# Reordering the border between projection and attention, and the head of the feed-forward, of a hybrid attention layer

### What is the reference?

```python
D_MODEL, SEQ, FOX_HEADS, FOX_HD = 1024, 2048, 8, 64
MLA_HEADS, MLA_NOPE, MLA_ROPE, MLA_V, Q_LORA, KV_LORA, D_FF = 8, 64, 32, 64, 256, 128, 4096
h = _rmsnorm(x, g_mix)
p = jnp.einsum('bsd,dc->bsc', h, w_in)
fq, fk, fv, f_logit, q_lat, kv_lat, k_rope_raw = jnp.split(p, IN_SPLITS, axis=-1)
logcum = jnp.cumsum(jax.nn.log_sigmoid(f_logit + b_f), axis=1)
# group A: softmax(fq fk^T / sqrt(64) + logcum_q - logcum_k, causal) fv
cq = jnp.einsum('bsr,rc->bsc', _rmsnorm(q_lat, g_q), w_q_up)       # nope and rotary part per head
ckv = jnp.einsum('bsr,rc->bsc', _rmsnorm(kv_lat, g_kv), w_kv_up)   # k_nope and v per head
# group B: softmax over [k_nope, rope(k_rope)] / sqrt(96), causal by chunks of 64, times v
x = x + jnp.einsum('bsc,cd->bsd', o, w_o)
u = jnp.einsum('bsd,df->bsf', _rmsnorm(x, g_mlp), w_ff1)
x = x + jnp.einsum('bsf,fd->bsd', jnp.square(jax.nn.relu(u)), w_ff2)
return _rmsnorm(x, g_final)
```

### Which lines change?

In the last block, both value halves stand ahead of the last keys: the order on TensorE is latents, front of the first value half, transpose of the misc columns of block 7, the rest of that half, the second half, two rotary products, keys, two rotary products. Before it was latents, transpose, first half, front of the second half, keys, four rotary and four plain products, and the rest of the second half with the maxima between its products. Now the maxima of head 0 stand between and behind the plain query products, and absorbed group 1 stands behind the first scores. VectorE does rotations 0 and 1 ahead of the last turned key. The last 256 columns of head 0's keys and gate sums are loaded from the staging buffers instead of `feat` and `aug`. At the feed-forward head, four more PSUM pieces take transposes 4 to 7, and the first two weight tiles are multiplied in halves of four chunks.

```diff
     def rest_ps(n, t):
-        return banks[5][:, 0, :] if t == 1 and n > 1 else banks[2][:, 1, :]
+        return banks[2][:, 1, :] if t == 0 else banks[3 if n == 1 else 5][:, 0, :]
...
+    def rope_part(r):
+        return (square[:, 0], square[:, 1], lat_sq, gate)[r][2 * ROPE:3 * ROPE]
...
-        read_values(LAST, 0)
-        read_front(LAST, 1)
+        for t in range(2):
+            read_values(LAST, t)
...
-            if r >= 2:
-                dve.wait_ge(rope_added, r - 1)
-            for k, out in enumerate((rope_raw(r), square[2 * ROPE:3 * ROPE, r % 2])):
+            for k, out in enumerate((rope_raw(r), rope_part(r))):
...
         rotate_key(LAST)
+        dve.wait_ge(summed, QTR * BLOCKS)
+        for r in range(2):
+            rotate(r)
         turned_key(LAST)
...
-        dve.wait_ge(summed, QTR * BLOCKS)
-        for r in range(4):
+        for r in range(2, 4):
             rotate(r)
...
-        def values_up_to(n, t, parts):
+        def values_up_to(n, t):
             if n > 1:
-                pe.wait_ge(v_read, 2 * (n - 2) + t + 1)
+                pe.wait_ge(v_read, 2 * (n - 2) + (2 if n == 2 else t + 1))
             for c in range(KC):
                 last = front_part(n, t, c)
             last.then_inc(front_done, 1)
+            if n == LAST and t == 0:
+                turn_misc(n - 1)
...
+        def rotary_up(t):
+            for m in (2 * t, 2 * t + 1):
+                last = query_up(rope_ps[t][:, m % 2, :], 4 + m)
+            last.then_inc(rope_done, 1)
...
             if n == LAST:
-                turn_misc(n - 1)
                 for t in range(2):
-                    values_up_to(n, t, 1 + (t == 0))
+                    values_up_to(n, t)
+                pe.wait_ge(up_landed, 16)
+                pe.wait_ge(q_split, 1)
+                pe.wait_ge(var_done, ORDER["x", LAST] + 1)
+                rotary_up(0)
...
             if n == LAST:
-                pe.wait_ge(up_landed, 16)
-                pe.wait_ge(q_split, 1)
                 pe.wait_ge(var_done, ORDER["lat", LAST] + 1)
-                for t in range(2):
-                    for m in (2 * t, 2 * t + 1):
-                        last = query_up(rope_ps[t][:, m % 2, :], 4 + m)
-                    last.then_inc(rope_done, 1)
+                rotary_up(1)
...
+        load_early(first_hi[FIRST_X:ROWS], aug[0], k_landed[0])
+
+        sp.wait_ge(p.k_high, 2 * (LAST - 1) + 1)
+        load_last(first_hi[0:HD], p.k_stage[0:HD, 0, 0, 0, :], k_landed[0])
+        sp.wait_ge(p.k_low, 2 * (LAST - 1) + 1)
+        load_last(first_lo[HD:P], p.k_stage[0:HD, 0, 1, 0, :], k_low_landed[0])
+        sp.wait_ge(p.gate_done, LAST)
+        for r, rows in enumerate(p.gate_rows):
+            load_last(first_hi[FIRST_X + r:FIRST_X + r + 1], rows[GATE0:GATE0 + 1, LAST % 2, :], k_landed[0])
...
-        load_keys(0, late)
...
-        load_sums(0)
-        load_low_keys(0, late)
...
-        act.wait_ge(p.v_done, 2 * LAST)
-        p.values_rest(LAST, 1)
-        for g in range(2):
-            high_absorbed(g)
         for i in range(2):
+            high_absorbed(i)
             exponentials(i)
...
-        pe.wait_ge(p.v_read, 2 * (LAST - 1))
+        pe.wait_ge(p.v_read, 2 * LAST)
         pe.wait_ge(p.krs_read, LAST)
         pe.wait_ge(p.gate_step, 3 * (LAST - 1) + 1)
-        for c in range(KC):
-            last = p.value_part(LAST, 1, c)
-            if c == KC - 1:
-                last.then_inc(p.v_done, 1)
-            k = c - (KC - len(maxima))
-            if k == 0:
-                pe.wait_ge(p.plain_high, 2)
-            if k >= 0:
-                score_chunk(maxima[k])
+        pe.wait_ge(p.k_read, 2 * LAST)
+        for m in range(4):
+            last = p.query_up(p.plain_ps[m // 2][:, m % 2, :], m)
+            if m % 2 == 1:
+                last.then_inc(p.plain_done, 1)
+            score_chunk(maxima[m])
+        for x in maxima[4:]:
+            score_chunk(x)
+        pe.wait_ge(p.plain_high, 2)
         pe.wait_ge(p.absorb_landed, 16)
         pe.wait_ge(p.var_done, p.lat_summed)
         pe.wait_ge(p.rope_in, 4)
         absorb_heads(range(GROUP))
         score_chunk(row)
-        pe.wait_ge(p.v_read, 2 * LAST)
+        scores(0)
         absorb_heads(range(GROUP, HEADS))
-        for i in range(2):
-            scores(i)
+        scores(1)
...
+    turn_ps += [u_ps[:, i, cols(k, OWN)] for k in range(2) for i in range(2)]
...
         def high_act(c):
-            act.wait_ge(turned, c + 1)
-            nc.scalar.activation(acts[0][:, c, :], turn_ps[c % 4], ACT.Identity, scale=gains[:, c:c + 1]
+            act.wait_ge(turned, c + 1 if c < 4 else KC)
+            if c >= 6:
+                act.wait_ge(act_ready, c - 1)
+            nc.scalar.activation(acts[0][:, c, :], turn_ps[c], ACT.Identity, scale=gains[:, c:c + 1]
...
+        def hidden_half(f, half):
+            i = TILE["in", f]
+            split(i)
+            for c in range(4 * half, 4 * half + 4):
+                pe.wait_ge(act_ready, c + 1)
+                last = product(h_ps[:, f % 2, 0:OWN], [w[i % RING][:, cols(c, P)] for w in ring],
+                               [a[:, c, :] for a in acts], c == 0, c == KC - 1)
+            if half:
+                last.then_inc(w_used, 1)
...
         for k in range(FOX, KC):
             if k == KC - 1:
+                pe.wait_ge(act_ready, 4)
                 for c in range(4, KC):
-
-                    pe.wait_ge(act_ready, c - 3)
                     turn(c, 0)
             part_out(*heads_out(k), 1, 1, False, k == KC - 1).then_inc(w_used, 1)
+        hidden_half(0, 0)
         for c in range(4, KC):
             turn(c, 1)
-        for f in range(LEAD):
-            hidden_in(f)
+        for f, half in ((1, 0), (0, 1), (1, 1)):
+            hidden_half(f, half)
```

More of the change, by code:

```diff
@@ L130 @@
     nq: Any
-    value_part: Any
     lm_done: Any
@@ L149 @@
     plain_high: Any
-    values_rest: Any
+    query_up: Any
+    k_read: Any
     store_values: Any
@@ L154 @@
     krs_read: Any
+    k_high: Any
+    gate_rows: Any
     gate_step: Any
@@ L158 @@
     rope_raw: Any
-    square: Any
+    rope_part: Any
+    ones_first: Any
     k_stage: Any
@@ L248, in project @@
     up_landed = sem("up_landed")
+    ones_first = sem("ones_first")
     rope_done, rope_in, rope_added = sem("rope_done"), sem("rope_in"), sem("rope_added")
@@ L272, in product, with query_up @@
                                   skip_group_check=shared)
+        return op
+    def query_up(out, m):
+        for i in range(2):
+            op = nc.tensor.matmul(out, up[:, i, cols(m, P)], ql_n[:, i, :], start=i == 0, stop=i == 1)
         return op
@@ L400, in low_keys @@
                                     ALU.subtract).then_inc(k_low, 1)
+        nc.gpsimd.memset(v_first[:, :, :, HD:], 1.0).then_inc(ones_first, 1)
         for n in range(BLOCKS):
@@ L720, in _ @@
                 variance(("x", 0))
-            if i == KC + 3:
-                inverse(("x", 0), rstd[:, 0, :])
             if i == KC + 6:
@@ L732, in _ @@
             read_keys(1, b)
+        inverse(("x", 0), rstd[:, 0, :])
         read_queries()
@@ L798, in turn_misc @@
                 pe.wait_ge(gate_step, 3 * (n - 2) + 1)
-                pe.wait_ge(v_read, 2 * min(n, LAST - 1))
+                pe.wait_ge(v_read, 2 * n)
             for t in range(2):
@@ L810, in values_up_to @@
             last.then_inc(front_done, 1)
[L811 to L819, removed]
-                for c in range(KC):
-                    last = rest_part(n, t, c)
-                last.then_inc(v_done, 1)
-        def query_up(out, m):
-            for i in range(2):
-                op = nc.tensor.matmul(out, up[:, i, cols(m, P)], ql_n[:, i, :], start=i == 0, stop=i == 1)
-            return op
+            if n == LAST and t == 0:
+                turn_misc(n - 1)
+            if n == 1:
+                pe.wait_ge(v_read, 1)
+            elif t == 0:
+                pe.wait_ge(lat_in, n)
+            else:
+                pe.wait_ge(krs_read, n - 1)
+                pe.wait_ge(gate_step, 3 * (n - 2) + 1)
+            for c in range(KC):
+                last = rest_part(n, t, c)
+            last.then_inc(v_done, 1)
+        def rotary_up(t):
+            for m in (2 * t, 2 * t + 1):
+                last = query_up(rope_ps[t][:, m % 2, :], 4 + m)
+            last.then_inc(rope_done, 1)
         def over_partitions(out, parts):
@@ L905, in _ @@
         pe.wait_ge(var_done, ORDER["x", 1] + 1)
-        values_up_to(1, 1, 2)
+        values_up_to(1, 1)
         for n in range(2, BLOCKS):
@@ L910, in _ @@
             pe.wait_ge(lat_in, n - 1)
-            pe.wait_ge(v_read, 2 * (n - 2) + (2 if n == 2 else 1))
+            pe.wait_ge(v_read, 2 * (n - 2) + 1)
             for c in range(KC):
@@ L940, in _ @@
             if n == LAST:
-                pe.wait_ge(up_landed, 16)
-                pe.wait_ge(q_split, 1)
                 pe.wait_ge(var_done, ORDER["lat", LAST] + 1)
```

(45 more changed lines are left out.)

### What did one profiled run look like?

The page is one execution under the profiler, slowest core; times in us unless marked ns, Lnnn a source line. Parts: engine busy times, 40 slices in busy tenths (PEclk is TensorE's granted clock), DMA queues, the critical chain, the costliest instruction groups (busy, mean ns, idle before and its releaser), DMA issues.

```text
span 661.2 us, 11354 instructions; the slowest of 8 cores (657.2 to 661.2 us)
## 1 busy us (share of the span) xinstructions
PE 636.9 (96%) x4454; PEld 576.8 (87%) x4454; DVE 431.7 (65%) x772; ACT 323.8 (49%) x548; POOL 94.7 (14%) x72
## 2 busy tenths in 40 slices
PE   4999999999999899999999999999999999999995
PEld 4999999999999898788888866668799999999994
DVE  5888695856648639656766567978575555555554
ACT  5757535454454454474333334444455444444443
POOL 1227231333313105420000010100000000000000
PEclk9999999999999999899999999999999999999998
DMA  7955423332423436454544030035467556565521
GB/s 231 303 165 160 125 79 111 86 99 86 139 88 101 132 76 151 97 130 111 116 103 92 3 158 0 1 129 160 158 199 232 181 188 188 185 182 181 187 95 63
DMA packets 71765, 87.14 MB, mean 132 GB/s; under 512 B 37400, under 2 KB 56152, under 8 KB 71192
## 3 DMA queue, kind: packets, MB, share of 16 engines
q1 hardware_dynamic: 71713, 86.43, 44.6%
HBM read 72.65 MB, written 13.80 MB: 131 GB/s over the span
## 4 chain that ended last, share of the span: by engine, by line
PE 87%; DVE 6%; DMA 3%; ACT 2%; issue 1%; SPq 0%; POOL 0%; DVEq 0%; POOLq 0%; ACTq 0%
PE psum L2149 30%; PE psum L271 29%; PE psum L1788 5%; PE psum L1802 5%; PE psum L1519 5%; PE psum L1487 2%; PE psum L1489 2%; PE psum L1434 2%; DMA p_raw_rest<-w_kv 2%; PE psum L1443 1%; DMA p_raw_rest<-w_q 1%; PE psum L1444 1%; PE psum L831 1%; DVE f_part_max L1347 1%; PE psum L1493 1%
## 5 line engine op out<-in xcount | busy, mean ns | idle before, releaser
L271 PE MATMUL psum<-k_work_hi,p_wk_hi 128*128 128x256 f32 x320 | 93.4, 292 | 1.8 <-issue 1.1
L271 PE MATMUL psum<-k_work_lo,p_wk_hi 128*128 128x256 f32 x320 | 90.0, 281 | 0.0
L271 PE MATMUL psum<-k_work_hi,p_wk_lo 128*128 128x256 f32 x320 | 89.9, 281 | 0.0
L2019 DVE TENSOR_TENSOR c_w_lo<-k_w_raw,c_w_hi 128x1024 fp32r<-128x1024 f32 x48 | 58.4, 1221 | 32.5 <-ACT c_w_hi L1932 32.5
L271 PE MATMUL psum<-k_value_home,k_work_hi 128*128 128x296 f32 (+1 forms) x256 | 75.2, 294 | 0.0
L271 PE MATMUL psum<-k_value_home,k_work_lo 128*128 128x296 f32 (+1 forms) x256 | 74.9, 293 | 0.0
L271 PEld LDWEIGHTS psum<-k_work_hi,p_wk_hi 128*128 128x128 f32 x320 | 60.3, 188 | 2.7 <-issue 1.3
L271 PEld LDWEIGHTS psum<-k_work_lo,p_wk_hi 128*128 128x128 f32 x320 | 60.3, 188 | 0.4
L271 PEld LDWEIGHTS psum<-k_work_hi,p_wk_lo 128*128 128x128 f32 x320 | 60.3, 189 | 0.0
L2149 PE MATMUL psum<-k_work_hi,c_w_hi 128*128 128x256 f32 x176 | 49.6, 282 | 0.8 <-DVE k_work_lo L2024 0.8
L1932 ACT ACTIVATE c_w_hi<-k_w_raw 128x1024 fp32r<-128x1024 f32 x48 | 48.9, 1046 | 1.1 <-PE psum L1802 1.1
(11 more groups left out here) (269 smaller groups left out, 1801.5 us busy)
## 6 DMA issues: line engine op xcount, KB each, us to landing
k_w_raw<-w_ff SPq DMA_DIRECT2D x64, 512.0 KB, 4.7
k_work_raw<-x_t SPq DMA_DIRECT2D x32, 256.0 KB, 3.8
feat<-k_latt SPq DMA_DIRECT2D x32, 256.0 KB, 2.9
p_raw_rest<-w_kv SPq DMA_DIRECT2D x7, 596.0 KB, 10.2
v_dram<-p_raw_rest SPq DMA_DIRECT2D x16, 256.0 KB, 2.7
k_w_raw<-w_o SPq DMA_DIRECT2D x8, 512.0 KB, 6.7
p_raw_rest<-w_q SPq DMA_DIRECT2D x6, 384.0 KB, 8.9
p_wk_hi<-feat SPq DMA_DIRECT2D x4, 512.0 KB
```

Of the source, the lines that this page charges most:

```text
L271: op = nc.tensor.matmul(out, w[i], a[j], start=start and k == 0, stop=stop and k == 2, skip_group_check=shared)
L2019: nc.vector.tensor_tensor(w_lo[i % RING], raw[:, i % RAW, :], w_hi[i % RING].bitcast(F32), ALU.subtract).then_inc(w_ready, 1)
```

### How long did it take before?

| what | value |
|---|---|
| median of 3 executions | 663.53 us (662.74 to 680.15) |
| the profiled execution, its time | 663.11 us |
| its span on the slowest core | 661.2 us |
| TensorE matmul busy | 636.9 us (96%) |
| VectorE busy | 431.7 us (65%) |
| ScalarE busy | 323.8 us (49%) |
| GpSimd busy | 94.7 us (14%) |
| share of TensorE in the chain that ended last | 87% |
| DMA, mean over the span | 132 GB/s |

### What was predicted before the run?

The prediction took TensorE to bound the kernel, with only its idle stretches and the clock lost after them to win. 663.5 less 3.0 (border) and 1.4 (feed-forward head) gave 659.1 us, range 656.5 to 662.8 us.

### What happened to the run time?

About level: a run takes 0.48% more time than it did.

The changed kernel takes 666.45 us (median of 6 executions, 665.61 to 668.66). Against the executions of the kernel before at 662.74 and 663.53 us, its ratio is 1.0048, with a 95% interval of 1.0033 to 1.0064: it is slower by about 3 us, where 659.1 us had been forecast.

The account below looks back on a forecast made before the run.

Parts of the forecast that it names:

- 3.0 for the border: Border between projection and attention: the 3.5 us gain up to the first scores, set at 3.0 us with some loss of clock.
- The wait for the last turned key: Transpose at 229.01 us: the first value half covers TensorE's 2.39 us wait and 1.7 us of lost clock, gaining 4.1 us.
- some 2 us near the third maximum: Border, near 257.6 us: the third maximum holds TensorE up by some 2 us, taking part of the first gain.
- some loss: Border: loss of clock that lowers the gain up to the first scores from 3.5 to 3.0 us.
- 3.5 us for everything up to here: Up to the first scores: they come at about 264.5 instead of 269.1 us, less absorbed group 1 (1.1 us).
- The feed-forward head, "1.4 us": Feed-forward head: half tiles of 1.44 us each cover the two waits of 0.78 and 0.85 us, gaining 1.4 us.
- The strongest way to the other side: Border: early rotations delay last key read and latent norm 2 to 3 us; third-maximum hole grows to 4 us; 665 us.

### Why was the prediction wrong?

The main cause of the measured 666.45 us is the statement `inverse(("x", 0))`, which the change moved behind the first key reads. With this statement alone put back, cores at full clock took 658.8 us on average and 663.4 with it moved: 4.6 us (4.4 over all executions on that chip), which is more than the 3 us by which the kernel became slower. The rest of the change, timed with that statement put back against the kernel before, gave 1.5 us at the lower clock and 2.8 us in one pair of executions at full clock, where 4.4 had been forecast.

- **The step that failed: the sum priced only the border and the feed-forward head.** The forecast was 663.5 us less 3.0 for the border and 1.4 for the feed-forward head. The diff also moved VectorE's four operations of this inverse, and the prediction gives them no term; the excerpt of the diff ahead of it had left the statement out. In the old place they filled time in which VectorE waits for ScalarE's weight parts (1.85 us of idle time are there without them). In the new one they stand in the chain that TensorE waits for: key reads, inverse, query reads, rotation, transpose of block 1. There they took 4.0 us (56.90 to 60.94), TensorE waited 3.1 us, and its granted clock fell to 0.83 over 62 to 72 us, 1.7 us more (on seven of eight cores). Against this, a wait of 1.15 us at 56.8 is gone; by the code that comes from the other PSUM bank for one value product, which no run tested alone. TensorE's first product also happened to start 1.1 us earlier on the core compared, of which 0.6 us was left at 53 us. The head lost 2.9 us there.

- **The wait for the last turned key, "4.1 us": the mechanism was right, the size only on some cores.** The prediction added the idle time and the lost clock in front of this transpose. The first value half now covers it, the wait of 2.39 us is gone, and 222 to 236 us is busy throughout at a clock of 1.00. But the 1.7 us of clock were lost by only four of eight cores of the kernel before; the others waited just as long and kept their clock (1.00 over 228 to 236 us on core 0, 0.79 on core 4). On such cores there was only the idle time to win.

- **The wait in the border, "some 2 us near the third maximum": about the right size by luck, at another place and for another reason.** The products from the end of the keys to the first maximum fell from query and value products of some 8 us to 3.0 us. The first maximum needs constant rows that are loaded over a weight, so the load is issued only behind the end of the keys (in the kernel with the inverse early at 253.7 us, the keys having ended at 252.2), and the maximum started at 257.2, after 2.1 us of idle time. The prediction has no term for the clock in the border beyond "some loss": behind this wait and those between the maxima it fell on all eight cores of the changed kernel (0.98 over 222 to 300 us, and 0.91 on the slowest core), where it had fallen on four before (0.96 there, 1.00 on the others). With all maxima put behind the query products, the wait moved to the third maximum (1.6 us) and VectorE's read, as predicted for the change, but the clock then was 0.57 to 0.86 over 24 us, by core, and the kernel took 6.1 us more.

- **"3.5 us for everything up to here": it was 0.9 us on a core whose clock had fallen before, and less than nothing on the others.** From the 601st matmul, in the projection, to the first score mask the changed kernel needed 181.1 us on core 4, with one fall of the clock, and the kernel before 183.5 with two; without any it was 180.7 in the kernel before (core 0) and 180.6 to 180.8 with the inverse early. The waits of 2.39 and 1.26 us had become 2.1, 0.5 and 0.6 us and shorter ones at VectorE's pace. Absorbed group 1 (1.1 us) then comes behind the first scores, and the way to the latent stage grew by 1.5 us.

- **The feed-forward head, "1.4 us": nothing in waits.** The two waits of 0.78 and 0.85 us are gone, but the third weight tile needs the PSUM piece that the first relu frees, and that relu stands at the end of ScalarE's chain from the last transpose. This is that chain, ScalarE, after:

```profile
476.05 0.87 ACT L1954 ACTIVATE k_work_hi<-psum,c_gains 128x256 fp32r<-128x256 f32 x2 [0.24 <-DVE k_work_lo L2042]
476.81 1.05 ACT L1948 ACTIVATE c_w_hi<-k_w_raw 128x1024 fp32r<-128x1024 f32 x1
477.76 1.05 ACT L1989 ACTIVATE k_lat_hi<-k_work_raw 128x1024 fp32r<-128x1024 f32 x1
...
478.99 1.06 ACT L1989 ACTIVATE k_lat_hi<-k_work_raw 128x1024 fp32r<-128x1024 f32 x1
...
480.04 0.36 ACT L1962 ACTIVATE c_relu<-psum 128x256 f32<-128x256 f32 x1
```

Two high parts, a weight split, two sums of squares and only then the relu, at 480.04; TensorE goes on at 480.55. The last transpose itself now comes half a microsecond later, as a half tile stands before it. From the first transpose to the last matmul it was 187.5 us before and after. With the old head put back it was 187.1 to 187.4 us on four cores and 188.6 to 189.0 on the four whose clock fell behind the holes, 1.4 us in the kernel's time: filling the holes paid by the clock alone, and neither in the kernel before nor in the changed one had the clock fallen there in the first two traces.

- **The strongest way to the other side**, early rotations that delay the last key read until a hole of 4 us opens at the third maximum, was priced at 665 us. That this is close to the measured time is luck: the hole there did not open, and most of the loss came 190 us earlier.

What stays open: why some cores lose the clock behind a hole and others don't, whether the new order of the border makes these falls more frequent (with the inverse early one of four full-clock cores had one there, and four of the eight cores of an execution at the lower clock), and what the moved inverse costs in the kernel before at full clock, since that run had nearly only the lower clock.

### What carries over to other kernels?

Price every moved statement of a diff, also the small ones far from the place that the change is about: find what the engine did in the old place (here it waited for weights) and who stands behind the statement in the new one. A filled hole is worth what the next wait leaves of it, so follow the chain of the other engines to the next product that needs them before counting the hole. And in a kernel that TensorE bounds, a hole costs its idle time and, on some cores, about 1.7 us more in clock; the slowest core pays for both.

### What did the runs show of the hardware?

- The same wait doesn't cost the same on each core. Behind 2.39 us of idle time, core 0 of the kernel before kept a clock of 1.00 over 228 to 236 us and core 4 had 0.79; their spans are 657.4 and 661.2 us.
- A long stretch at a lower clock without any hole: 160 us of the projection at 0.81, from 16 to 19 us on. It came by pairs of neighbouring cores (0 and 1, 2 and 3, 4 and 5, 6 and 7) and not by die: in the traces both cores of a pair have it within 0.3 us of one another, and one execution had it on cores 0, 1, 4 and 5 alone. In none of the executions of the later runs did the two cores of a pair differ. A product of 128x256 followed the last every 0.134 us there and every 0.119 us otherwise. On cores 0 and 1 of the changed kernel, which had waited 3.1 us at 66 us, the stretch began at 77 us instead; they took 681.9 and 682.3 us and cores 4 and 5, where it began at 18 us, 677.4 and 675.2.
- The four operations of the inverse took 0.42, 0.42, 0.29 and 0.42 us without company (46.38 to 48.04 in the kernel before, for block 1) and 0.41, 0.84, 1.28 and 1.40 at 56.90 us, while GpSimd subtracted the key parts (57.87 us on, for 2.8 us) and summed squares. The Trainium skill, "SBUF — State Buffer", section "Who interferes with whom", says that a VectorE instruction with two inputs in SBUF contends with a GpSimd instruction that reads SBUF, and that some with one input do so in their two-port modes. Which mode an operation ran in no trace here shows, but the times agree with it: the same four operations grew from 1.7 us to 4.0 us. In the old place the one-input operation took 1.27 us as well (34.70 us in the kernel before, beside 1.31 us of GpSimd from 34.51 on).
